# The 16-token tile goes last in the output projection and router; the second slot product goes behind the first expert's gate and up product

**Profiler page.** How to read it: one execution, slowest core, us unless ns; L and a number is a source line. 1 busy time by engine, 2 the same in 40 slices (tenths; PEclk the granted TensorE clock), 3 DMA queues, 4 the chain that set the end, 5 groups by cost and what they waited for, 6 DMA issues and landing times.

```text
span 1750.3 us, 30305 instructions
## 1 busy us (share of the span) xinstructions
PE 1489.7 (85%) x11834; PEld 1157.7 (66%) x11834; DVE 713.2 (41%) x1718; ACT 589.2 (34%) x1051; POOL 343.4 (20%) x235
## 2 busy tenths in 40 slices
PE   3999976989999599988569999689899986998782
PEld 3878976976776455555358799689678664555451
DVE  5136988044362411111152299851454324111114
ACT  5234454355422011111143355444554120111112
POOL 4201240220300022222132023313003001222210
PEclk8988996989999599999879899789899977999996
DMA  6111240111253799999642023202114377999994
GB/s 228 49 49 49 97 147 9 68 61 67 83 195 120 298 350 387 387 394 391 242 173 96 5 94 121 75 22 102 44 43 139 134 275 264 388 378 396 396 370 170
DMA packets 91990, 321.95 MB, mean 184 GB/s; under 512 B 15376, under 2 KB 15760, under 8 KB 75232
## 3 DMA queue, kind: packets, MB, share of 16 engines
q1 hardware_dynamic: 75376, 289.46, 43.9%
q0 software_dynamic: 10240, 17.33, 3.0%
q10 hardware_dynamic: 6256, 13.51, 2.1%
HBM read 302.49 MB, written 34.01 MB: 192 GB/s over the span
## 4 chain that ended last, share of the span: by engine, by line
PE 54%; SPq 17%; DVE 15%; issue 6%; DMA 4%; ACT 3%; POOL 0%; ACTq 0%; DVEq 0%; POOLq 0%
PE ps L737 15%; PE ps L760 12%; SPq L555 10%; SPq L561 6%; PE ps L1039 5%; PE ps L747 3%; PE ps L980 3%; DMA r<-w_expert_up 2%; PE ps L1060 2%; DVE sc L1373 2%; PE ps L960 2%; PE ps L988 1%; PE ps L728 1%; PE ps L902 1%; PE ps L803 1%
## 5 line engine op out<-in xcount | busy, mean ns | idle before, releaser
L760 PE MATMUL ps<-x_high,chunk_high_a 128*128 128x264 f32 x896 | 266.5, 297 | 8.4 <-POOL gate_up_low L2114 6.3
L760 PE MATMUL ps<-x_high,gate_up_low 128*128 128x264 f32 x896 | 262.6, 293 | 0.0
L760 PE MATMUL ps<-x_low,chunk_high_a 128*128 128x264 f32 x896 | 262.5, 293 | 0.0
L2114 POOL TENSOR_TENSOR gate_up_low<-gu_ring,chunk_high_a 128x1024 fp32r<-128x1024 f32 x56 | 135.7, 2436 | 468.4 <-ACT chunk_high_a L1753 468.4
L760 PEld LDWEIGHTS ps<-x_high,chunk_high_a 128*128 128x128 f32 x896 | 177.3, 198 | 13.8 <-issue 13.3
L760 PEld LDWEIGHTS ps<-x_low,chunk_high_a 128*128 128x128 f32 x896 | 177.4, 198 | 0.0
L760 PEld LDWEIGHTS ps<-x_high,gate_up_low 128*128 128x128 f32 x896 | 177.1, 198 | 0.0
L1659 DVE COPY r<-ps 128x512 f32<-128x512 f32 x64 | 44.2, 691 | 302.6 <-PE ps L1028 302.6
L2165 POOL DMA_INDIRECT r<-xrow,idx x64 | 61.3, 957 | 493.7 <-PE ps L1028 260.4
L737 PE MATMUL ps<-gate_up_low,x_high 128*128 128x512 f32 (+1 forms) x352 | 144.7, 411 | 0.0
L2040 ACT ACTIVATE r<-ps 128x256 f32<-128x256 f32 x64 | 24.5, 383 | 313.7 <-PE ps L1039 313.7
(11 more groups left out here) (337 smaller groups left out, 3025.4 us busy)
## 6 DMA issues: line engine op xcount, KB each, us to landing
gu_ring<-w_in SPq DMA_DIRECT2D x20, 2048.0 KB, 9.2
r<-w_expert_down SPq DMA_DIRECT2D x44, 512.0 KB, 19.2
gu_ring<-w_expert_gate SPq DMA_DIRECT2D x20, 1024.0 KB, 19.2
gu_ring<-w_expert_up SPq DMA_DIRECT2D x20, 1024.0 KB, 24.1
dn_ring<-w_expert_down SPq DMA_DIRECT2D x40, 512.0 KB, 19.0
expert<-w_expert_gate SPq DMA_DIRECT2D x12, 1024.0 KB, 17.5
expert<-w_expert_up SPq DMA_DIRECT2D x12, 1024.0 KB, 23.4
expert<-w_expert_down SPq DMA_DIRECT2D x24, 512.0 KB, 19.1
```

What stands on the lines that cost most here:

```text
L760: last = mm(o[:, lo:hi], w[:, c, quarter(name, j)], x[:, c, lo:hi], start=c == 0 and k == 0, stop=c == KC - 1 and k == 2)
L2114: G.tensor_tensor(low[:, :, cols], w[:, :, cols], high[:, :, cols].bitcast(F32), ALU.subtract).then_inc(sem["low_p"], 1)
```

**Starting point.**

| what | value |
|---|---|
| median of 3 runs | 1740.31 us |
| the profiled execution's own time | 1751.9 us |
| its span | 1750.3 us |
| PE busy | 1489.7 us (85%) |
| DVE busy | 713.2 us (41%) |
| ACT busy | 589.2 us (34%) |
| chain that ended last, PE | 54% |
| chain that ended last, SPq (queue that issues the weight loads) | 17% |
| HBM read | 302.49 MB |

**Computes.**

```python
h = h + merged @ w_out[layer]
h = h + hier_moe(rmsnorm(h, ffn_norm_g[layer]), router_group_w[layer], router_group_b[layer],
                 router_expert_w[layer], router_expert_b[layer], w_expert_gate[layer],
                 w_expert_up[layer], w_expert_down[layer])
...
# in hier_moe: a top-1 group of four, then the top two of its eight experts
pg_top, g_sel = lax.top_k(pg, 1)
pe_top, e_sel = lax.top_k(pe, EXPERT_TOP_K)
...
# each of the 32 experts, for the tokens that chose it
act = jax.nn.silu(a) * u * c[:, :, None].astype(h.dtype)
return jnp.einsum('nef,efd->nd', act, d_w)
```

**Patch.** The tiles of the projection, norm and router go in the order 1, 2, 3, 4, 0. The job slot2 is taken out of the list; its product is made behind expert 0's gate and up product, in a free half of a PSUM quarter, and VectorE reads it after it has copied expert 0's transposed rows. Expert 6's gate and up weights are now requested ahead of expert 4's down weights.

```diff
+TAIL = [1, 2, 3, 4, 0]
 def output_order():
     w, x, r = (lambda half, i: ("wo", half, i)), (lambda i: ("xt2", i)), (lambda i: ("ro", i))
-    yield from [w(0, 0), w(0, 1), w(0, 2), w(0, 3), w(1, 0), w(1, 1), w(1, 2), x(0), w(1, 3), r(0), x(1),
-                w(0, 4), r(1), x(2), w(1, 4), r(2), x(3), r(3), x(4), r(4)]
+    yield from [w(0, 1), w(0, 2), w(0, 3), w(0, 4), w(1, 1), w(1, 2), x(1), w(1, 3), r(1), x(2), w(1, 4), r(2), x(3),
+                w(0, 0), r(3), x(4), w(1, 0), r(4), x(0), r(0)]
 def norm_order():
-    yield from [w(0, 0), w(0, 1), w(0, 2), w(0, 3), w(1, 0), w(1, 1), x(0), w(1, 2), x(1), w(1, 3), x(2),
-                r(0), w(0, 4), x(3), r(1), w(1, 4), x(4), r(2), r(3), r(4)]
+    yield from [w(0, 1), w(0, 2), w(0, 3), w(0, 4), w(1, 1), x(1), w(1, 2), x(2), w(1, 3), r(1), x(3), w(1, 4), r(2),
+                x(4), w(0, 0), r(3), w(1, 0), x(0), r(4), r(0)]
...
-    last["wo0"], last["wo1"] = (jobs.index(("wo", half, NT - 1)) for half in range(2))
-    add(("rank",), ("slot",), ("slot2",))
+    last["wo0"], last["wo1"] = (jobs.index(("wo", half, TAIL[-1])) for half in range(2))
+    add(("rank",), ("slot",))
...
+        late_slots = slab(2)[:, 512:512 + NBLK]
...
-                sp.wait_ge(*at("pe_done", JOBS[("slot2",)] + 1))
-                settle(sp)
-                load_down(HEAD + 2, 2)
...
                 load(RING, RING - HEAD, down_too=False)
+                sp.wait_ge(*at("slot2_done", 1))
+                settle(sp)
+                load_down(HEAD + 2, 2)
                 load(RING + 1, RING - 1)
...
+                def slots_of(o, m_, w_):
                     for n in range(2 * NT):
-                        last = mm(s[0:m_, 0:w_], Amr[0:TS[n % NT], n, 0:m_], Bmr[0:TS[n % NT], n, 0:w_], start=n == 0, stop=n == 2 * NT - 1)
-                    last.then_inc(sem["pe_done"], 1)
+                        last = mm(o[0:m_, 0:w_], Amr[0:TS[n % NT], n, 0:m_], Bmr[0:TS[n % NT], n, 0:w_], start=n == 0, stop=n == 2 * NT - 1)
+                    return last
...
                     gate_up(e, u, 1 if last else b, use)
+                    if first:
+                        pe.wait_ge(*at("am2_ready", 1))
+                        slots_of(late_slots, P, NBLK).then_inc(sem["slot2_done"], 1)
                     if not last:
                         transposes(e + 1, 1 - u)
...
                 expert(1, RING - 1, 0, 0)
+                pe.wait_ge(*at("sct_ready", 1))
...
+                rows(0, 0)
+                dve.wait_ge(*at("slot2_done", 1))
+                v2 = late_slots
                 ts(vt[0:SLOTS, 0, NE:], v2[0:SLOTS, NE:], LT + 0.5, -float(LT), ALU.is_gt, ALU.mult)
...
-                norm_rms(0)
                 norm_rms(1)
-                for i in range(NT):
-                    store_rows(i)
-                    if i + 2 < NT:
-                        norm_rms(i + 2)
-                    take_rows(i)
+                store_rows(0, 1)
+                norm_rms(2)
+                for turn, i in enumerate(TAIL[:-1]):
+                    if turn < NT - 2:
+                        take_rows(i)
+                    store_rows(turn + 1, TAIL[turn + 1])
+                    if turn + 2 < NT:
+                        if turn + 3 == NT:
+                            take_rows(TAIL[-2])
+                        norm_rms(TAIL[turn + 2])
+                take_rows(TAIL[-1])
```

More of the change, by code:

```diff
@@ L186 @@
 PER_SLAB = [len([n for n in JOBS.values() if n % 4 == s]) for s in range(4)]
-DVE_OPS, ACT_OPS = 274, 14
+DVE_OPS, ACT_OPS = 275, 14
 PER = dict(
@@ L194 @@
     qb_ready=HP, kw_ready=HP, sq_ready=HH, ya_ready=1, mx_ready=40, p_ready=40, pn_ready=40, pt_used=20, mg_ready=8,
-    xw0=48, xw1=32, rt_ready=2, rt_exp=2, c_ready=1, ab_ready=1, idx_ready=1, base_ready=1, sct_ready=1, xg_clear=1, am2_ready=1,
+    xw0=48, xw1=32, rt_ready=2, rt_exp=2, c_ready=1, ab_ready=1, slot2_done=1, idx_ready=1, base_ready=1, sct_ready=1, xg_clear=1, am2_ready=1,
     g_load=32, par_load=48, lb_ready=1, lb_ln=1, xg0=16 * NE // 2, xg1=16 * NE // 2, t_done=NE, x_ready=NE, g_done=NE,
@@ L700, in chunk, with norm_transposes @@
                     return gu_ring[:, n % 2, :]
-                def norm_transposes(job, k0, i):
+                def norm_transposes(job, k0, i, turn):
                     s = take((job, i))
-                    pe.wait_ge(*at("xn_ready", k0 + i + 1))
+                    pe.wait_ge(*at("xn_ready", k0 + turn + 1))
                     settle(pe)
                     for c in range(KC):
-                        last = tr(s[:, c * P:c * P + TS[i]], xn[0:TS[i], i % 2, c:D:KC], ident[0:TS[i], 0:TS[i]])
+                        last = tr(s[:, c * P:c * P + TS[i]], xn[0:TS[i], turn % 2, c:D:KC], ident[0:TS[i], 0:TS[i]])
                     last.then_inc(sem["pe_done"], 1)
@@ L764, in _ @@
                 for i in range(NT):
-                    norm_transposes("xt", 0, i)
+                    norm_transposes("xt", 0, i, i)
                 token_major("k2", 512, xl, ("k2",))
@@ L993, in _ @@
                     if job[0] == "wo":
-                        token_major(f"wo{job[1]}", 512, ml, ("wo", job[1]), (job[2],), job[1:] == (0, 0))
+                        token_major(f"wo{job[1]}", 512, ml, ("wo", job[1]), (job[2],), job[1:] == (0, TAIL[0]))
                     elif job[0] == "xt2":
-                        norm_transposes("xt2", NT, job[1])
+                        norm_transposes("xt2", NT, job[1], TAIL.index(job[1]))
                     else:
@@ L1010, in _ @@
                 last.then_inc(sem["pe_done"], 1)
-                for m_, w_, name, ready in ((SLOTS, NE, "slot", "ab_ready"), (P, NBLK, "slot2", "am2_ready")):
-                    s = take((name,))
-                    pe.wait_ge(*at(ready, 1))
+                def slots_of(o, m_, w_):
                     for n in range(2 * NT):
-                        last = mm(s[0:m_, 0:w_], Amr[0:TS[n % NT], n, 0:m_], Bmr[0:TS[n % NT], n, 0:w_], start=n == 0, stop=n == 2 * NT - 1)
-                    last.then_inc(sem["pe_done"], 1)
+                        last = mm(o[0:m_, 0:w_], Amr[0:TS[n % NT], n, 0:m_], Bmr[0:TS[n % NT], n, 0:w_], start=n == 0, stop=n == 2 * NT - 1)
+                    return last
+                s = take(("slot",))
+                pe.wait_ge(*at("ab_ready", 1))
+                slots_of(s, SLOTS, NE).then_inc(sem["pe_done"], 1)
                 for s_ in range(4):
@@ L1186, in low_part, with norm_row @@
                     tt(low[:, :, cols], w[:, :, cols], high[:, :, cols].bitcast(F32), ALU.subtract).then_inc(sem["low_v"], 1)
-                def norm_row(k0, i):
-                    dve.wait_ge(*at("rms_ready", k0 + i + 1))
+                def norm_row(k0, i, turn):
+                    dve.wait_ge(*at("rms_ready", k0 + turn + 1))
                     dve.wait_ge(*at("g_load", 16 * (1 + (k0 > 0))))
@@ L1193, in norm_row @@
                     n = TS[i]
-                    if i >= 2:
-                        done(("xt2" if k0 else "xt", i - 2))
+                    if turn >= 2:
+                        done(("xt2", TAIL[turn - 2]) if k0 else ("xt", turn - 2))
                         if k0:
-                            dve.wait_ge(*at(f"xw{i % 2}", 16 * (i // 2)))
-                    stt(xn[0:n, i % 2, :], h[0:n, i, :], rstd[0:n, i:i + 1], gB[0:n, :], ALU.mult, ALU.mult).then_inc(
+                            dve.wait_ge(*at(f"xw{turn % 2}", 16 * (turn // 2)))
+                    stt(xn[0:n, turn % 2, :], h[0:n, i, :], rstd[0:n, i:i + 1], gB[0:n, :], ALU.mult, ALU.mult).then_inc(
                         sem["xn_ready"], 1)
@@ L1203, in _ @@
                     for i in range(NT):
-                        norm_row(0, i)
+                        norm_row(0, i, i)
                 else:
@@ L1549, in _ @@
                         tt(o, job_slab(job)[0:n, 0:512], o, ALU.add).then_inc(*free(job))
-                        if half == 0 and i < 4:
-                            low_part("wo1", i)
+                        if half == 0 and TAIL.index(i) < 4:
+                            low_part("wo1", TAIL.index(i))
                     elif job[0] == "xt2":
-                        norm_row(NT, i)
+                        norm_row(NT, i, TAIL.index(i))
                     else:
@@ L1641, in _ @@
                 V.tensor_copy(nov[0:1, 0:1], inc[0:1, NE - 1:NE]).then_inc(sem["base_ready"], 1)
[L1642 to L1651, removed]
                 V.tensor_copy(lb, lb1)
@@ L1668, in _ @@
                 rows(0, 0)
+                dve.wait_ge(*at("slot2_done", 1))
+                v2 = late_slots
+                ts(vt[0:SLOTS, 0, NE:], v2[0:SLOTS, NE:], LT + 0.5, -float(LT), ALU.is_gt, ALU.mult)
+                link(ts(vt[:, 3, :], v2, 0.5, FAR, ALU.is_lt, ALU.mult))
+                link(stt(vt[0:SLOTS, 2, NE:], vt[0:SLOTS, 0, NE:], -1.0, v2[0:SLOTS, NE:], ALU.add, ALU.add))
+                link(tt(idx[:, NE:], vt[0:SLOTS, 2, NE:], vt[0:SLOTS, 3, NE:], ALU.add))
```

(8 more changed lines are left out.)

**After the run.** Faster: a run takes 0.75% less time than it did.

The changed kernel took 1728.74 us in the median of six runs (1723.72 to 1732.2), the kernel before 1740.96 us (1735.98 to 1749.34, six runs): ratio 0.9925, 95% interval 0.9906 to 0.9943. In a later series the two took 1723.9 and 1743.08 us, ratio 0.9886 (0.9865 to 0.9907). The change made the kernel faster, by 12 us in the first series and 19 us in the second.

What follows compares the result with a forecast made beforehand. The prediction took the weight stream to bound most of the expert stage. Per layer, 8 less 2.7 gave 5.3 us by the request and 5.5 us by idle time; it took 5 us, 10 in all: 1730.5 us, range 1724 to 1737.5.

Steps and rivals of the forecast that it cites:

- the expert stage is bound by the weight stream: Most of the expert stage waits on weights; what counts is DMA idle time before the stream is continuous, some 12 to 13 us.
- a late 16-token tile lets routing start 7 us sooner: After the last projection product, norm, transposes and router take 8 us instead of 19.0 us; about 4.4 us move ahead of it.
- the slot product, out of the way, saves another 1 us: The second slot product no longer holds back expert 0's transposes, saving perhaps 1 us; the row gather then sets the start.
- The whole way to the request: Expert 6's weights requested at about 607 us instead of 615.05 us, 8 us sooner before what is given back.
- Two things were said to be given back: Later requests for experts 1 to 3, some 4 us, and expert 4's down weights after expert 6's request, 2.7 us of stream.
- The later start of the stream: Requests of experts 1 to 3 come some 4 us later, since the last product of each projection half comes later.
- The 1 MB of expert 4's down weights: These weights, 2.7 us of stream, moved in idle time before and now come after expert 6's request.
- 12.5 us of idle time: DMA idle time before the continuous stream; by idle time the gain was 12.5 less 4 less 3, 5.5 us.
- The way to the other side: First gathers under the full stream and experts 1 to 3's weights come so late that idle time only moves ahead; about 1744 us.

**Why the prediction was right, and where its terms were off.**

The main cause of the outcome is the tile order, that is, that the 16-token tile goes last in the output projection, norm and router. With this half of the change alone the kernel took 1720.76 and 1719.99 us in two series, against 1743.8 and 1743.08 us before. With the other half alone, the second slot product behind expert 0's gate and up product and expert 4's down weights behind expert 6's request, it took 1741.98 us, no difference from 1743.8 us. What this order changes in the trace is above all the time in which the DMA engines stand still ahead of the continuous weight stream, between the requests of expert 1 and expert 8: 15.7 us in a layer before, 7.9 us with the whole change, 5.9 us with the tile order alone, 15.9 us (mean of two layers) with the late slot product alone. A second trace gave 16.6, 7.5 and 6.6 us for the first three.

- That the expert stage is bound by the weight stream, so that only idle DMA time ahead of it counts, held. The stage from expert 1's request to the reading back of the results fell from 313.5 and 310.5 us to 300.7 and 300.0 us in the two layers. Less the 3.5 us by which expert 1's request comes later (61.5 instead of 58.0 us behind the projection's weights at the same clock), that is 9.3 and 6.9 us, 16 us in all (18 us in its second trace); the same sum is 22 and 19 us in the two traces of the tile order alone (times: 23 us less in both series) and 2 us for the slot product alone (time: 2 us less). The measured 12 and 19 us of the whole change lie on either side of its 16 and 18.
- The step that a late 16-token tile lets routing start 7 us sooner held in direction and was sized too low. It starts 9.1 us sooner: behind the last projection product come 6.45 us, not the 8 us forecast, where 19.0 us were, and the last product comes 3.5 us later, not 4.4. The last transposes take 1.04 us (at a mean granted clock of 0.75) where those of a 128-token tile took 1.77 us (at 0.50), and their copy 0.29 instead of 1.03 us; the last router product, for which the prediction had the 0.64 us of a row at clock 1.00, takes 1.16 us at 0.50.
- The step that the slot product, out of the way, saves another 1 us ahead of expert 6's request, because the gather then sets the start, held: expert 6's request comes 44.0 to 44.4 us behind expert 1's with the whole change and 45.1 to 45.4 us with the tile order alone, 1.2 us apart in the mean of four layers each. The whole way to the request was forecast 8 us shorter; it came 10.5 us sooner in the first layer (58.4 less 44.4 less 3.5 us). The gather did take over. Before, with the stream nearly empty, a gather landed 3.1 us after its issue (3.0 to 3.3), and the slot product was what held the transposes; now the first gather runs under the full stream and takes 7.50 us, and it lies on the chain.
- Two things were said to be given back. The later start of the stream was 3.5 us (forecast: some 4). The 1 MB of expert 4's down weights, 2.7 us, was not measured by itself. With the tile order alone, where these weights are asked for ahead of expert 6's and the slot product is made ahead of the experts, expert 7's request comes 2.0 and 0.3 us sooner in the two layers than with the whole change (1.4 and 1.7 us in the second traces), although expert 6's comes 0.8 to 1.4 us later. The prediction booked 1 us for the slot product on one side and 2.7 us on the other, and did not draw what follows from its own terms, that this half of the change is worth less than nothing. In idle DMA time it is, on top of the tile order, by 2 us in each layer in one pair of traces and 1 us in the other; in the time, where the medians side by side differ by 3.9 us and the intervals overlap, that sign is likely and not shown.
- A term was missing. Two stores of normalised rows, 512 KB each, had run in the middle of the weight stream; with the new order only one of 64 KB does. The stage moves 1 MB less in each layer (110 and 108 MB before, 109 and 107 MB after), and at 389 GB/s that is an estimated 2.6 us; no run moves the stores alone. Without it the idle time alone would give 15.7 less 7.9 less 3.5, 4.3 us in a layer; with it 6.9 us, where 5 were forecast. The traces have 9.3 us in the first layer and 6.9 us in the second. The rest lies in part behind expert 8's request, where the DMA engines stood still 16.1 and 19.1 us before and 14.1 and 20.7 us after; why, no run shows.

That the sum came out near (1730.5 us against 1728.74 us) is in part luck. For a layer the prediction took 12.5 us of idle time as gone and gave 3 us of it back, 9.5 us in all; the idle time fell from 15.7 to 7.9 us, 7.8 us. This forecast, 1.7 us too kind, stood against the missing term of 2.6 us. And the change measured 12 us in one series and 19 us in the other: the 1723.9 us of the second lie just below the forecast range of 1724 to 1737.5 us.

The way to the other side, that later gathers and the later weights of experts 1 to 3 only move the idle time ahead, did not come about: the gather cost 4.4 us more, but the slot indices that it waits for were there 12.7 us sooner counted from expert 1's request (578.87 less 551.96 against 596.30 less 556.66 us), 9.2 us sooner after the 3.5 us are taken off, and the weights of expert 6 were asked for 10.5 us sooner. The idle time did not move ahead, it fell by half.

**What to carry to other kernels.**

In a stage that a weight stream binds, count the microseconds in which the DMA engines stand still before the stream is continuous, and the bytes of everything else that runs in it; a shorter chain to the first late request was worth here only what it took out of these two. Where tiles have different sizes, put the small one last in a chain of norm, transpose and product that nothing overlaps: the tail is then that of 16 rows and not of 128. And before a small product is moved off one engine's path to "later", look at which request waits behind its new place: here a product of 1.55 us went from a wait that cost about 1 us to a place between two weight requests, 5.7 us apart before and 7.3 to 8.5 us after.

**What the runs showed of the hardware.**

- An indirect gather of 64 rows landed 3.1 us after its issue in the kernel before, where the weights ran out while it was under way (the DMA share fell from 1.01 to between 0.29 and 0.42), and 7.1 to 7.5 us after its issue in the changed kernel (7.50, 7.13 and 7.21 us), at a share of 1.02. The three gathers of the kernel before between 590 and 612 us:

```profile
DMA to landing us min/median/max: 3.0/3.1/3.3
```

The Trainium skill, "DMA: Bandwidth & Descriptors", section "Queues, rings and completion order", says that each DMA engine goes round its queues packet by packet, so two queues with work take turns on an engine. The trace agrees as far as it goes: the gather landed at 587.5 us, while the weights asked for ahead of it kept the engines busy until about 591 us, so it did not wait for them all.

- The mean granted clock of TensorE between 120 and 160 us was 0.81 in one trace and 0.90 in another of the same kernel, and between 340 and 460 us 0.91 and 0.94; the request of the projection's weights came at 498.6 and 492.1 us, 6.6 us apart. The Trainium skill, "TensorE: Matmul & The Clock Gate", section "What's actually happening", says that the number of slow matmuls varies from run to run in the same kernel; the two traces of the changed kernel agree, with 173 and 204 matmuls done in the same 40 us. A difference of two profiled spans is therefore no measure of a change of this size; durations between two events of the changed stage are.
